# RWKV chunk recurrence: half of the masked value products moved from ahead of the inverse to behind it

### Which function is being tuned?

```python
    def step(state, inp):
        r_t, w_t, k_t, v_t, kk_t, kka_t = inp
        s_kk = jnp.einsum('bhvk,bhk->bhv', state, kk_t)
        state = state * w_t[:, :, None, :] - s_kk[..., None] * kka_t[:, :, None, :] + v_t[..., None] * k_t[:, :, None, :]
        return state, jnp.einsum('bhvk,bhk->bhv', state, r_t)
...
    _, o = lax.scan(step, s0, xs)
```

### Which lines change?

The products of half x = 1 leave the first lot. They are issued behind the last level of the inverse, into the bank b3, where two side steps stood; those two side steps follow behind the first U. ScalarE copies half x = 0 from b6 where it copied both, and half x = 1 from b3 behind its copy of the first U. The waits follow the two copies.

```diff
-                for x in range(2):
+                def values(x, bank):
                     for b in range(NB):
                         for hh in range(2):
                             for hf in range(2):
-                                mm = te.matmul(b6[rows(hf), x * T + b * P + hh * HD:x * T + b * P + hh * HD + HD],
+                                mm = te.matmul(bank[rows(hf), b * P + hh * HD:b * P + hh * HD + HD],
                                                G2[rows(hf), 2 * hh + b, x], VX[rows(hf), hf, b, hh * HD:(hh + 1) * HD], start=True, stop=True)
-                mm.then_inc(E.sem, E.one("AV"))
+                    return mm
+
+                values(0, b6).then_inc(E.sem, E.one("AV"))
...
-                step_side(2)
+                te.wait_ge(V.sem, V.at("inv4T", i))
+                te.sem_inc(passed, 1)
+                values(1, b3).then_inc(E.sem, E.one("AV1"))
                 te.wait_ge(V.sem, V.at("inv5TT", i))
                 te.wait_ge(S.sem, S.at("AVO", i))
...
                         if q > 1:
                             te.wait_ge(V.sem, V.at(f"o{q - 2}", i))
+                        else:
+                            te.wait_ge(S.sem, S.at("AVO1", i))
...
-                    step_side((1, 0, 0, 2)[q])
+                    step_side((3, 0, 0, 2)[q])
...
-                a.activation(AVO, b6[:, :].rearrange("p (m c) -> p m c", m=4), ACT.Copy).then_inc(S.sem, S.one("AVO"))
+                a.activation(AVO[:, 0:2], b6[:, 0:T].rearrange("p (m c) -> p m c", m=2), ACT.Copy).then_inc(S.sem, S.one("AVO"))
...
+                    if q == 0:
+                        a.wait_ge(E.sem, E.at("AV1", i))
+                        a.activation(O, b3[:, 0:T].rearrange("p (m c) -> p m c", m=2), ACT.Copy).then_inc(S.sem, S.one("AVO1"))
...
-                    v.wait_ge(S.sem, S.at("AVO", i))
+                    v.wait_ge(S.sem, S.at("AVO1", i))
...
                         v.wait_ge(E.sem, E.at(f"R{q}", i))
+                        v.wait_ge(S.sem, S.at("AVO", i))
```

### Where does the old version spend its time?

The page is one execution under the profiler, slowest core; times in us unless marked ns, Lnnn a source line. Parts: engine busy times, 40 slices in busy tenths (PEclk is TensorE's granted clock), DMA queues, the critical chain, the costliest instruction groups (busy, mean ns, idle before and its releaser), DMA issues. The chain is left out here.

```text
span 3183.7 us, 73397 instructions
## 1 busy us (share of the span) xinstructions
PE 3114.5 (98%) x24736; PEld 2758.8 (87%) x24736; DVE 2238.6 (70%) x4909; ACT 1719.8 (54%) x3662; POOL 282.0 (9%) x270
## 2 busy tenths in 40 slices
PE   8999999999999999999999999999999999999998
PEld 7999888889897888888889998888899978888887
DVE  6777576667886677777677775766588767777776
ACT  5665454432495555555565665443426955555555
POOL 1323111110000000000022321111000000000000
PEclk9999999999999999999999999999999999999999
DMA  4322232233225555555442323322422255555554
GB/s 156 102 102 89 95 113 93 92 111 138 98 73 178 191 185 187 195 185 188 175 143 81 109 76 109 113 92 92 158 102 86 67 197 190 185 188 193 185 187 163
DMA packets 122814, 434.94 MB, mean 137 GB/s; under 512 B 15808, under 2 KB 18112, under 8 KB 122048
## 3 DMA queue, kind: packets, MB, share of 16 engines
q1 hardware_dynamic: 122688, 433.31, 39.1%
HBM read 432.21 MB, written 1.05 MB: 136 GB/s over the span
## 5 line engine op out<-in xcount | busy, mean ns | idle before, releaser
L2585 PE MATMUL bank<-x_both,u_parts 128*128 128x512 f32 x1536 | 557.8, 397 | 0.0
L2569 PE MATMUL bank<-v_parts,act_high 128*128 128x512 f32 x1024 | 404.9, 395 | 4.4 <-DVE v_parts L2525 2.7
L2571 PE MATMUL bank<-v_parts,act_low 128*128 128x512 f32 x1024 | 399.9, 391 | 0.0
L2581 PE MATMUL bank<-x_both,u_parts 128*128 128x256 f32 x1536 | 399.5, 281 | 0.0
L2570 PE MATMUL bank<-v_parts,act_high 128*128 128x512 f32 x1024 | 398.8, 389 | 0.0
L2695 DVE TENSOR_TENSOR u_parts<-u_raw,u_parts 128x512 fp32r<-128x512 f32 x384 | 265.6, 692 | 183.6 <-ACT u_parts L2638 180.0
L353 PE MATMUL bank<-x_parts,w_parts 128*128 128x256 f32 x1248 | 387.5, 310 | 1.5 <-DVE w_parts L338 1.1
L2525 DVE TENSOR_TENSOR v_parts<-v_raw,v_parts 128x512 fp32r<-128x512 f32 x512 | 330.1, 686 | 35.7 <-ACT v_parts L2520 34.0
L354 PE MATMUL bank<-x_parts,w_parts 128*128 128x256 f32 x1248 | 352.1, 282 | 0.0
L355 PE MATMUL bank<-x_parts,w_parts 128*128 128x256 f32 x1248 | 351.9, 282 | 0.0
L2638 ACT ACTIVATE u_parts<-u_raw 128x512 fp32r<-128x512 f32 x384 | 242.4, 632 | 186.2 <-PE bank L2585 146.6
(11 more groups left out here) (386 smaller groups left out, 6226.1 us busy)
## 6 DMA issues: line engine op xcount, KB each, us to landing
v_raw<-in_v SPq DMA_DIRECT2D x256, 512.0 KB, 3.5
u_raw<-in_u SPq DMA_DIRECT2D x192, 512.0 KB, 4.3
ring<-in_w_side SPq DMA_DIRECT2D x80, 512.0 KB, 3.5
ring<-in_w_gdn SPq DMA_DIRECT2D x64, 512.0 KB, 3.5
ring<-in_w_rwkv SPq DMA_DIRECT2D x46, 512.0 KB, 3.5
ring<-in_w_gdn_side SPq DMA_DIRECT2D x32, 512.0 KB, 3.5
ring<-in_u SPq DMA_DIRECT2D x32, 512.0 KB, 3.8
u_ring<-in_u SPq DMA_DIRECT2D x32, 512.0 KB, 3.5
```

The lines of the kernel that those rows point to most:

```text
L2569: te.matmul(ps, f32r(w_hi), f32r(x_hi), start=start, stop=False, **kw)
L2571: return te.matmul(ps, f32r(w_lo), f32r(x_hi), start=False, stop=stop, **kw)
L2581: return te.matmul(banks[r % 4][:, T:2 * T], f32r(u_lo[:, cols]), f32r(xhigh[:, k]), start=False, stop=stop)
L2585: mm = te.matmul(banks[r % 4][:, :].rearrange("p (x t) -> p x t", x=2), f32r(u_hi[:, cols]), f32r(x_both[:, :, k]), start=(k == 0), stop=( ...
```

### How long did it take before?

| | before |
|---|---|
| time, median of 3 | 3186.74 us |
| profiled execution | 3185.47 us, its span 3183.7 us |
| granted TensorE clock | 0.998 |
| TensorE matmul (PE) busy | 3114.5 us, 98% |
| TensorE weight load (PEld) busy | 2758.8 us, 87% |
| VectorE (DVE) busy | 2238.6 us, 70% |
| ScalarE (ACT) busy | 1719.8 us, 54% |
| GpSimd (POOL) busy | 282.0 us, 9% |

### Did it help?

Change in run time: +0.36%.

The changed kernel takes 3200.80 us, the median of 6 runs (3193.13 to 3202.22), against 3186.64 us for the kernel before (6 runs, 3184.28 to 3190.03). The ratio is 1.0036 with a 95% interval of 1.0027 to 1.0046: slower, by 0.36%. The forecast was 3193.5 us with a range up to 3198.0. A second, later set gave 3197.73 us (5 runs, 3194.84 to 3201.38) against 3187.21 us (10 runs), ratio 1.0035 (1.0021 to 1.0049); its median lies inside the forecast's range.

What follows compares the result with a forecast made beforehand. TensorE, 98% busy, was taken to bound the kernel: 0.53 us lost less 0.08 us won gives 0.45 us a body, 7.2 us over 8 bodies in each of 2 layers, so 3193.5 us, range 3188.5 to 3198.0.

Steps and rivals of the forecast that it cites:

- 0.08 us back ahead of the inverse: First lot: of the 0.47 us moved out, only 0.08 us is won, as the inverse's first product waits for ScalarE's copy.
- 0.19 us earlier for U: End of the inverse: the first U starts at 153.91 instead of 154.10, 0.18 us behind VectorE's last sum.
- 0.72 us of side steps behind it: Behind the first U: two displaced side steps, six matmuls at 0.12 us each, add 0.72 us.
- a sum of 0.45 us: Each RWKV body: 0.53 us lost at the inverse's end less 0.08 us won ahead of it, 0.45 us slower.
- The strongest other way: Copy's gap half as long, less switching behind U: about 0.2 us a body won, 3184 us; no separate chance given.

### Why was the prediction right in its direction and too low in its size?

**The main cause.** Eight bodies in each layer compute the same recurrence: seven run in a loop, the eighth is its own copy of the code. In each, eight short products (16 records of 64x64 matmuls, 0.47 us) were moved out of a place where they cost nearly nothing into one where they cost their whole time. In the old place, ahead of the triangular inverse, TensorE has to wait for ScalarE's copy of T anyway; with 16 records fewer the next product starts only 0.11 us sooner, and 0.05 us of that are left at the inverse's last level. In the new place, behind the inverse, the first U (the first chunk's product with TT) starts 0.22 us sooner still, because the short products cover VectorE's last sum for less time than the two side steps did (three 128-row matmuls each); those side steps, 0.12 us a matmul, are then paid in full behind U, 0.67 us on the way to the first state, and 0.06 us come at the second step. In all a looped body takes 0.46 us more, 6.5 us in the fourteen. Two runs show that the old place was nearly free: eight products put back there, their result unused, lengthen a body of the changed kernel by 0.06 us, and the same eight products on top of the whole lot lengthen a body of the kernel before by 0.46 us.

**The looped body: right, term by term.** The prediction had 0.08 us back ahead of the inverse (0.11 measured, 0.05 kept), 0.19 us earlier for U (0.22 from the last level on), 0.72 us of side steps behind it (0.67), and a sum of 0.45 us (0.46). The 0.06 us at the second step were not in it: there VectorE's sum starts 0.51 us behind the matmul that it adds, where it was 0.42 before, and why is not shown.

**The steps that failed.** The prediction multiplied 0.45 us by 8 bodies in each of 2 layers, 7.2 us, and gave nothing to the clock. In the profiled execution the span grew by 12.55 us. The fourteen looped bodies took 6.45 of it, as forecast. The two last bodies took 3.23 where the forecast had 0.9, the lower clock 4.95 where it had nothing, and all else gave 2.1 back. The late code alone would not have carried the time out of the range: 3186.6 us and the 9.7 us of all sixteen bodies make 3196.3, below the bound of 3198.0. The lower clock came on top.

**The last body: code that comes late.** It lost 1.39 us in the first layer and 1.84 in the second. Only 0.31 and 0.32 us of that are the price of the order. The rest is TensorE waiting 1.25 and 1.52 us longer than usual in the middle of a group of matmuls, less 0.17 us that the kernel before waited there too. It goes on 2.4 us behind the start of a transfer of the instruction queue, and with eight short products fewer in front that transfer starts 11.7 and 11.9 us into the body, where it started at 10.3 and 9.5 before. Putting eight unused products back into the last body alone took the two long waits away; restoring the order of the last body alone did so too and gave 3194.3 us (ratio 1.0017, 1.0008 to 1.0027). Without the waits the sixteen bodies would have come to 6.5 + 0.6 = 7.1 us, the 7.2 us of the forecast.

The Trainium skill, in "Runtime: NRT & Kernel Launch", section "Instruction fetch mechanics", says that code streams to an engine in blocks of 16 KiB, fetched while the block before it is executed, and that the crossing is mostly hidden. The trace agrees on blocks (the transfers of the queue are of 16384 bytes) and shows that the crossing is not hidden here: 1.3 to 2.1 us in each of four last bodies of the changed kernel.

**What the range left out: the clock.** The profiled execution lost a further 1.69 and 3.26 us where TensorE was granted less than its full clock in later phases, in places where the profile of the kernel before had full speed. The prediction treated the clock as the same before and after. Such drops come and go from run to run in both kernels: the kernel before spreads from 3183.5 to 3192.3 us with its mean clock between 0.999 and 0.996. At equal mean clock the changed kernel is 7 to 12 us slower, in line with the 9.7 us of the sixteen bodies. Dense work added to the kernel before also brought drops at the same two places, so they need no gap or stall. Whether the change makes them more frequent (9 of 11 runs at 0.997 or less, against 15 of 34) stays open, and so does how much of the distance between the medians, 14.2 us in the first set and 10.5 in the second, is luck of the clock.

**The strongest other way.** The prediction's rival had half the gap for ScalarE's copy and more saved in switching between long and short matmuls. Neither came: the gap was there in full, and where a run put one long matmul between two short groups it took 0.28 us longer to give way than in its old place.

### What carries over to other kernels?

Work that stands in an engine's wait is nearly free (0.06 us for 0.46 us of it here), and moving it to a busier place costs its whole time even if nothing is added: before moving it, subtract from its length what the next instruction would wait for without it. Count separately the bodies that are copies of the code outside the loop; there the place of an instruction in the program can matter as much as its time, and a few short instructions fewer ahead of a dense stretch can expose a transfer of code, 1.3 us and more in each last body here. A gap of a third of a microsecond between two groups of 64x64 matmuls was filled well by more of them and badly by one 128-row matmul, of which only 0.06 us of the expected 0.3 came back.

### What did the runs show of the hardware that I had not expected?

- In the last body TensorE stood 1.3 to 2.1 us between two matmuls with no wait in the code, in each of the six last bodies in three traces whose instruction transfer started later than 11.5 us into the body. Where it started at 10.15 and 10.32 us (the second of these in the kernel before) the wait was 0.27 and 0.17 us, and where it started by 9.7 us there was none in the middle of a group (in one kernel TensorE was 0.36 us late at the start of the group, not explained). In the eight late cases TensorE went on 2.4 to 2.6 us behind the start of the transfer. Eight more products in front took 2.4 us off the two layers.
- A 128x256 f32 matmul took 0.35 us from its start to the next one ahead of side projections, and 0.63 us with 64x64 groups on either side.
- The same kernel on one core spread by 0.3% with its mean granted clock between 0.999 and 0.996, nearly as much as the whole effect of the change (0.36%).
